# Sums over four partition groups: VectorE copies and additions in place of a TensorE product with ones

### What is the reference?

```python
def rmsnorm(x, g):
    y = x * lax.rsqrt(jnp.mean(x * x, axis=-1, keepdims=True) + EPS)
    return y * g

def reference(x, ...):
    for i in range(2):
        h = rmsnorm(x, pre_norm[i])      # the sums of squares in question
        if i == 0:   # proj = h @ w_in (1024 x 3072), gated conv and pooling, then @ w_out
            m = even_layer(h, ...)
        else:        # u, v, z = h @ w_in; u * (tril(w_s) layernorm(v) + b) * silu(z), @ w_out
            m = odd_layer(h, ...)
        x = x + rmsnorm(m, post_norm[i])
    return x
```

### What was edited?

The product, its semaphore and its units of `psG` go. VectorE copies the four groups' partial sums side by side onto partitions 0 to 31 and adds them. GpSimd adds EPS and takes the power on those 32 partitions. In a new unit `vb`, VectorE copies the factors to the other three groups, and ScalarE's `pre` waits for that. In the list `ssum` and `var` move in some places, and `vb` stands ahead of the first `pre` that needs it.

```diff
@@ _order(), layer 0, steps 2 to 7 @@
-            st += [("A", k, 1)] + nxt(("pre", 0), ("pre", 1)) + [("conv", k, 1)]
+            st += [("A", k, 1)] + nxt(("vb", 0), ("pre", 0), ("pre", 1)) + [("conv", k, 1)]
...
-            st += prv(("pst", 2)) + mid3 + nxt(("pre", 2), ("pre", 3)) + [("B", k, 2)]
+            st += prv(("pst", 2)) + mid3 + nxt(("vb", 1), ("pre", 2), ("pre", 3)) + [("B", k, 2)]
@@ _order(), the other steps of layer 1 @@
-            st += [("H", k, 0), ("pst", p, 1)] + mid2 + [("S", k, 0), ("yh", k, 0)] + nxt(("pre", 0))
+            st += [("H", k, 0), ("pst", p, 1)] + mid2 + [("S", k, 0), ("yh", k, 0)] + nxt(("vb", 0), ("pre", 0))
...
-            st += [("S", k, 4), ("H", k, 4), ("yh", k, 4)] + nxt(("pre", 2))
+            st += [("S", k, 4), ("H", k, 4), ("yh", k, 4)] + nxt(("vb", 1), ("pre", 2))
@@ TensorE @@
-                elif kind == "ssum":
-                    if k == NPE and j == 0:
-                        e.wait_ge(s_blk, 16)
-                    e.wait_ge(a_sq, nSq["sq", k, 2 * j + 1])
-                    bank_free(s, "q")
-                    e.matmul(out=bank(s, "q")[:, 0:8], lhsT=blk, rhs=c_ss(k, 8 * j, 8 * j + 8), start=True,
-                             stop=True).then_inc(p_ss, 1)
@@ ScalarE @@
                     if k >= NPE:
+                        e.wait_ge(d_vb, 3 * (2 * (k - NPE) + j // 2 + 1))
@@ VectorE @@
-                if kind == "var" and k >= NPE:
-                    lo, hi = vcols(k, j)
-                    e.wait_ge(p_ss, 2 * (k - NPE) + j + 1)
-                    e.tensor_scalar(out=c_var(k, lo, hi), in0=bank(("ssum", k, j), "q")[:, 0:8], scalar1=EPS,
-                                    scalar2=None, op0=ALU.add).then_inc(d_var, 1)
+                if kind == "ssum":
+
+                    n = 2 * (k - NPE) + j
+                    if n > 1:
+                        e.wait_ge(d_var, n - 1)
+                    e.wait_ge(a_sq, nSq["sq", k, 2 * j + 1])
+                    for a in range(4):
+                        e.tensor_copy(out=gat[0:32, n % 2, a, :], in_=c_ss(k, 8 * j, 8 * j + 8)[32 * a:32 * a + 32, :]
+                                      ).then_inc(d_gat, 1)
+                    e.wait_ge(d_gat, 4 * (n + 1))
+                    e.tensor_reduce(out=c_var(k, 8 * j, 8 * j + 8)[0:32, :],
+                                    in_=gat[0:32, n % 2, :, :].rearrange("p a c -> p c a"),
+                                    axis=mybir.AxisListType.X, op=ALU.add).then_inc(d_var, 1)
+                elif kind == "vb":
+
+                    e.wait_ge(g_r, nVar["var", k, j])
+                    for a in (1, 2, 3):
+                        i = e.tensor_copy(out=c_r(k, 8 * j, 8 * j + 8)[32 * a:32 * a + 32, :],
+                                          in_=c_r(k, 8 * j, 8 * j + 8)[0:32, :])
+                        i.then_inc(d_vb, 1)
@@ GpSimd @@
                     else:
                         e.wait_ge(d_var, nSum1["var", k, j])
-                    e.tensor_tensor(out=c_r(k, lo, hi), in0=c_var(k, lo, hi), in1=neghalf(hi - lo),
-                                    op=ALU.pow).then_inc(g_r, 1)
+                        e.tensor_scalar(out=c_var(k, lo, hi)[0:32, :], in0=c_var(k, lo, hi)[0:32, :], scalar1=EPS,
+                                        scalar2=0.0, op0=ALU.add, op1=ALU.add).then_inc(g_eps, 1)
+                        e.wait_ge(g_eps, nVar[s])
+                        e.tensor_tensor(out=c_r(k, lo, hi)[0:32, :], in0=c_var(k, lo, hi)[0:32, :],
+                                        in1=neghalf(hi - lo)[0:32, :], op=ALU.pow).then_inc(g_r, 1)
```

More of the change, by code:

```diff
@@ L88, in _order @@
             st += [("pst", p, 1)] + mid2 + [("B", k, 1)] + nxt(("ssum", 0), ("var", 0), ("sq", 2))
-            st += [("A", k, 2)] + nxt(("sq", 3), ("pre", 0), ("pre", 1)) + [("out", p, 2), ("pvar", p, 2), ("conv", k, 2)]
-            st += [("pst", p, 2)] + mid3 + nxt(("tr", 0)) + [("B", k, 2)] + nxt(("ssum", 1), ("var", 1), ("tr", 1))
+            st += [("A", k, 2)] + nxt(("sq", 3), ("vb", 0), ("pre", 0), ("pre", 1)) + [("out", p, 2), ("pvar", p, 2), ("conv", k, 2)]
+            st += nxt(("ssum", 1), ("var", 1)) + [("pst", p, 2)] + mid3 + nxt(("tr", 0)) + [("B", k, 2)] + nxt(("vb", 1), ("tr", 1))
             st += [("A", k, 3)] + nxt(("pre", 2), ("pre", 3), ("tr", 2), ("tr", 3), ("gm", 0))
@@ L122, in _order @@
             st += [("S", k, 0), ("yh", k, 0), ("pst", p, 1)] + mid2 + [("wout1", k, 0)]
-            st += [("S", k, 1), ("H", k, 1), ("yh", k, 1), ("wout1", k, 1)] + nxt(("sq", 2))
-            st += [("S", k, 2), ("H", k, 2), ("yh", k, 2), ("wout1", k, 2)] + nxt(("ssum", 0), ("var", 0), ("sq", 3))
+            st += [("S", k, 1), ("H", k, 1)] + nxt(("ssum", 0), ("var", 0)) + [("yh", k, 1), ("wout1", k, 1)] + nxt(("sq", 2))
+            st += [("S", k, 2), ("H", k, 2), ("yh", k, 2), ("wout1", k, 2)] + nxt(("sq", 3), ("vb", 0))
             st += [("out", p, 2), ("pvar", p, 2)] + nxt(("pre", 0), ("pre", 1)) + [("pst", p, 2)] + mid3 + [("wout1", k, 3)]
             st += [("S", k, 3), ("H", k, 3), ("yh", k, 3)] + nxt(("tr", 0), ("ssum", 1), ("var", 1))
[L127 to L130, removed]
+            st += [("S", k, 4), ("H", k, 4), ("yh", k, 4)] + nxt(("vb", 1), ("pre", 2), ("pre", 3), ("tr", 1))
+            st += [("S", k, 5)] + nxt(("tr", 2)) + [("H", k, 5), ("yh", k, 5)]
+            st += [("out", p, 3), ("pvar", p, 3)] + nxt(("tr", 3)) + [("pst", p, 3)]
+            st += [("S", k, 6), ("H", k, 6), ("yh", k, 6)] + nxt(("gm", 0))
             st += [("S", k, 7), ("H", k, 7), ("yh", k, 7)]
@@ L219, in build_nc @@
         cst2 = sb("cst2_sb", [128, NA2], F32)
+        gat = sb("gat", [32, 2, 4, 8], F32)
         onesf = sb("onesf", [128, 128], F32)
@@ L244, in build_nc @@
             sem(n) for n in ("pool_eps", "half_done", "warm_done", "ones_done", "zeroed", "rcnt_done", "ident_done", "masked", "rowsums", "cterm_done")]
-        p_tr, p_ch, p_ss, p_fold, p_v, p_sv, p_out = [
-            sem(n) for n in ("pe_tr", "pe_chunk", "pe_ss", "pe_fold", "pe_v", "pe_sv", "pe_out")]
+        p_tr, p_ch, p_fold, p_v, p_sv, p_out = [
+            sem(n) for n in ("pe_tr", "pe_chunk", "pe_fold", "pe_v", "pe_sv", "pe_out")]
         a_table, a_sq, a_xs, a_fold, a_xa, a_za, a_xp, a_zp, a_vn, a_zh, a_po = [
@@ L252, in build_nc @@
         d_var, d_xs, d_hT, d_halo, d_h, d_g, d_c1, d_c2, d_xh, d_sum, d_pool, d_edge, d_yb, d_bn, d_agg, \
-            d_lnv, d_nm, d_sv, d_uz, d_pv, d_to, d_pg, d_tr, d_gm = [
+            d_lnv, d_nm, d_sv, d_uz, d_pv, d_to, d_pg, d_tr, d_gm, d_gat, d_vb = [
                 sem(n) for n in ("dve_var", "dve_xs", "dve_hT", "dve_halo", "dve_h", "dve_g", "dve_c1", "dve_c2",
                                  "dve_xh", "dve_sum", "dve_pool", "dve_edge", "dve_yb", "dve_bn", "dve_agg",
-                                 "dve_lnv", "dve_nm", "dve_sv", "dve_uz", "dve_pv", "dve_to", "dve_pg", "dve_tr", "dve_gm")]
+                                 "dve_lnv", "dve_nm", "dve_sv", "dve_uz", "dve_pv", "dve_to", "dve_pg", "dve_tr", "dve_gm", "dve_gat", "dve_vb")]
         g_r, g_c0, g_ya, g_lr, g_yh, g_pr, g_add = [
@@ L299, in build_nc @@
         parts = {"A": ("xa", "gc", "za", "gb"), "B": ("xp", "zp"), "fold": ("f0", "f1"), "V": ("v0", "v1"), "H": ("z", "u"),
-                 "S": ("s",), "tr": ("t",), "ssum": ("q",), "setup1": ("r0", "r1")}
+                 "S": ("s",), "tr": ("t",), "setup1": ("r0", "r1")}
         units, nCh = [], {}
@@ L434, in released @@
                     e.wait_ge(d_hT, nHT[q])
-                elif part == "q":
-                    e.wait_ge(d_var, nSum1["var", q[1], q[2]])
                 elif part == "r0":
@@ L620, in _ @@
                     rows = HAL if k < 0 else 128
+                    xi = xs[(nXs["sq", k, j] - 1) % 4]
                     e.wait_ge(g_r, nVar[var_of(k, j)])
-                    xi = xs[(nXs["sq", k, j] - 1) % 4]
                     if k >= NPE:
+                        e.wait_ge(d_vb, 3 * (2 * (k - NPE) + j // 2 + 1))
                         for g in range(4):
@@ L952, in _ @@
                         e.wait_ge(g_eps, nVar[s])
+                        e.tensor_tensor(out=c_r(k, lo, hi), in0=c_var(k, lo, hi), in1=neghalf(hi - lo),
+                                        op=ALU.pow).then_inc(g_r, 1)
                     else:
                         e.wait_ge(d_var, nSum1["var", k, j])
-                    e.tensor_tensor(out=c_r(k, lo, hi), in0=c_var(k, lo, hi), in1=neghalf(hi - lo),
-                                    op=ALU.pow).then_inc(g_r, 1)
+                        e.tensor_scalar(out=c_var(k, lo, hi)[0:32, :], in0=c_var(k, lo, hi)[0:32, :], scalar1=EPS,
[3 more added lines that the diff above has]
+                                        in1=neghalf(hi - lo)[0:32, :], op=ALU.pow).then_inc(g_r, 1)
                 elif kind == "A" and k >= 0:
```

### What did one profiled run look like?

One profiled execution on the slowest core, in us unless ns is written; L12 is line 12 of the kernel. 1 busy time (PEld: TensorE's weight loads), 2 busy tenths in 40 slices (PEclk: granted clock), 3 DMA queues, 4 the chain that ended last, 5 costly groups with the idle time before them and its releaser, 6 DMA issues.

```text
span 941.5 us, 16121 instructions; the slowest of 8 cores (938.7 to 941.5 us)
## 1 busy us (share of the span) xinstructions
PE 922.2 (98%) x4666; PEld 436.0 (46%) x4666; DVE 589.7 (63%) x993; ACT 426.7 (45%) x1103; POOL 430.8 (46%) x375
## 2 busy tenths in 40 slices
PE   5999999999999999999999999999999999999997
PEld 3544444444444444444444444444444444444443
DVE  3485687968868786786845555464555645555435
ACT  4363545454454535545264354544545355353312
POOL 6342434554343444436536363544535535355342
PEclk9999999999999999999999999999999999999999
DMA  9998344496233352524979434233243324441152
GB/s 181 189 193 219 112 118 135 107 171 187 68 135 107 96 134 92 176 69 108 223 163 188 148 113 134 83 120 112 92 134 126 99 90 114 111 135 46 57 146 112
DMA packets 62022, 121.05 MB, mean 129 GB/s; under 512 B 6624, under 2 KB 35680, under 8 KB 61936
## 3 DMA queue, kind: packets, MB, share of 16 engines
q1 hardware_dynamic: 53024, 103.10, 36.6%
q0 software_dynamic: 8912, 16.91, 12.3%
HBM read 103.34 MB, written 33.55 MB: 145 GB/s over the span
## 4 chain that ended last, share of the span: by engine, by line
PE 94%; DMA 2%; DVE 1%; issue 1%; ACT 1%; POOL 0%; DVEq 0%; SPq 0%; POOLq 0%; ACTq 0%
PE psG L446 57%; PE psO L589 22%; PE psG L546 12%; PE psG L559 2%; DMA Win<-win 1%; PE psG L589 1%; DMA ring<-x 1%; DVE tmpw L798 0%; PE psG L523 0%; ACT xs L625 0%; DVE hT L732 0%; DVE hT L752 0%; PE psG L533 0%; PE psG L568 0%; POOL small L955 0%
## 5 line engine op out<-in xcount | busy, mean ns | idle before, releaser
L446 PE MATMUL psG<-hT,Win 128*128 128x512 bf16 (+1 forms) x2592 | 571.7, 377 | 3.7 <-DMA Win<-win 2.8
L446 PEld LDWEIGHTS psG<-hT,Win 128*128 128x128 bf16 x2592 | 251.3, 98 | 288.4 <-issue 6.9
L991 POOL TENSOR_TENSOR ring<-ring,tmpo 128x1024 f32<-128x1024 f32 x60 | 147.9, 2465 | 84.2 <-DVE tmpo L920 84.2
L700 ACT ACTIVATE tmpo<-psO 128x1024 f32<-128x1024 f32 x60 | 61.2, 1020 | 122.9 <-PE psO L589 122.8
L589 PE MATMUL psO<-Wout,yT 128*128 128x512 bf16 x512 | 115.7, 379 | 0.0
L985 POOL TENSOR_TENSOR small<-small 128x1 f32<-128x1 f32 x64 | 42.9, 670 | 157.1 <-DVE small L896 154.2
L546 PE MATMUL psG<-Wv,hT 128*128 128x512 bf16 x512 | 113.1, 379 | 0.2 <-DVE tmpa L851 0.2
L625 ACT ACTIVATE xs<-ring,small 128x256 bf16<-128x256 f32 x224 | 93.5, 497 | 26.3 <-POOL small L955 26.3
L589 PE MATMUL psO<-Win,yT 128*128 128x512 bf16 x464 | 104.9, 379 | 0.0
L673 ACT ACTIVATE vbuf<-psG,small 128x512 bf16<-128x512 f32 x64 | 46.3, 773 | 119.3 <-DVE small L836 119.3
L980 POOL TENSOR_TENSOR yT<-tmpa,tmps 128x512 bf16<-128x512 f32 x64 | 80.7, 1271 | 32.9 <-DVE tmps L842 32.5
(11 more groups left out here) (87 smaller groups left out, 778.4 us busy)
## 6 DMA issues: line engine op xcount, KB each, us to landing
ring<-x SPq DMA_DIRECT2D x72, 512.0 KB, 5.2
ring<-x SPq DMA_DIRECT2D x224, 128.0 KB, 4.1
x<-ring SPq DMA_DIRECT2D x32, 512.0 KB, 3.8
out<-ring SPq DMA_DIRECT2D x31, 512.0 KB, 2.8
Win<-win POOLq DMA_DIRECT2D x8, 512.0 KB, 13.3
Win<-winz POOLq DMA_DIRECT2D x8, 512.0 KB, 14.0
Wout<-wout POOLq DMA_DIRECT2D x4, 512.0 KB, 21.5
Wv<-winv POOLq DMA_DIRECT2D x4, 512.0 KB, 15.5
```

What stands on the lines that cost most here:

```text
L446: i = e.matmul(out=dst, lhsT=Win[:, slot, dk, :], rhs=rhs[:, dk, :], start=(dk == 0), stop=(dk == 7))
L700: e.activation(out=tmpo[nOut[s] % 2][:, :], in_=pso(k, j), func=AF.Square, scale=RD, accum_out=c_pss(k, j)).then_inc(a_po, 1)
L991: e.tensor_tensor(out=x_in[:, :], in0=x_in[:, :], in1=tmpo[n % 2][:, :], op=ALU.add).then_inc(g_add, 1)
```

### How long did it take before?

| | |
|---|---|
| Time, three runs | 943.84 us lowest, 1021.27 us median, 1055.78 us highest |
| Profiled execution | 943.01 us, span of the slowest core 941.5 us |
| TensorE matmul | 922.2 us busy, 98% |
| VectorE | 589.7 us busy, 63% |
| ScalarE | 426.7 us busy, 45% |
| GpSimd | 430.8 us busy, 46% |
| Chain that ended last | TensorE 94%, DMA 2%, VectorE 1%, ScalarE 1%, issue 1% |

### What happened to the run time?

Run time went up by 7.2%.

The kernel became slower by 7.2%: 1012.89 us in the median of six executions, against 945.33 us for the kernel before; the ratio is 1.0718, with a 95% interval of 1.0699 to 1.0738. (The median of 1021.27 us in the table of before came from three executions, two of them disturbed by a lower granted clock on some cores; ratios leave such executions out.)

A forecast was written before the change was run, and what follows sets the result against it. The prediction took TensorE to bound the kernel. From the lowest measured time, 943.84 us, it took 4 us off for the products and gave back one for stray waits: 941 us, between 935 and 953.

The forecast's parts named there:

- TensorE bounds the kernel, and only a new wait of it can cost: TensorE, busy throughout 240 to 480 us: the end moves only by what leaves its stream or a new wait.
- The 28 products leave, 0.14 us each, 4 us in all: TensorE's products with the block of ones: each frees about 0.14 us, together 4 us, 0.4% of the time.
- The price of the new instructions: VectorE, per half tile: eight small instructions at 0.156 us, 1.25 us, with handovers about 1.5 us, 28 times.
- ScalarE should hardly wait: ScalarE's scaling, already behind GpSimd's power: three VectorE copies come between, some microseconds later in its order; hardly any wait.
- 31 to 38 us more of VectorE's time: VectorE's net added time over the run; its share of the first layer rises from 75% to about 80%.
- The gain multiply into the next tile's buffer is the tightest deadline: Gain multiply into hT at 236.56 us, beside a 16-matmul B unit of about 3.45 us before the next tile's first read.
- a delay of 1.5 us fits: Ahead of the next tile's first read of hT: even 1.5 us of delay on VectorE fits in about 3.45 us.
- The strongest way to a slower kernel: VectorE late in layer 1: bank releases and gain multiply slip about 31 us, 975 us; slower by over 2%: 0.08.

### Why was the prediction wrong?

The kernel took 1012.89 us, 7.2% more, where 941 us was forecast, between 935 and 953. The main cause: VectorE's new copies from SBUF to SBUF stand still (are held) while GpSimd executes, and ScalarE must wait for them before it scales the next tile. Of the 196 copies, 61 took over 0.3 us, and each of these ended within 0.04 us of the end of a GpSimd instruction. With all the copies made as additions over an axis of one element, at the same places and with the same waits, the kernel took 954.93 us in place of 1012.89, a ratio to the kernel before of 1.0127 in place of 1.0718: more than four fifths of the loss.

- **TensorE bounds the kernel, and only a new wait of it can cost.** Right as a frame. It is what happened: TensorE's idle time rose from 19.3 to 65.3 us.

- **The 28 products leave, 0.14 us each, 4 us in all.** Read from the distance of starts; no run took them away by themselves, so the gain stays an estimate. It could be no more than a few microseconds against 68 us.

- **The price of the new instructions: 0.156 us each, as for the addition they replace.** This is the step that failed, together with what was concluded from it, that ScalarE should hardly wait. The addition replaced read PSUM; seven of the eight new instructions are copies with source and target in SBUF. At their least the factors' copies took 0.160 us and the gathering copies (those of the four partial sums) 0.151 us, just the price forecast. In the mean they took 0.701 and 0.332 us, at most 2.30 and 1.99 us, because GpSimd's additions and products (2.35 us for 128x1024) ran at that time. I forecast 31 to 38 us more of VectorE's time; it was 89 us (678.5 against 589.7). With GpSimd's long addition cut into four pieces and nothing of VectorE changed, the longest factor copy fell to 1.17 us and the kernel to 981.85 us. The Trainium skill, in "SBUF — State Buffer", section "Who interferes with whom", says that a VectorE copy in a mode that uses two ports and a GpSimd instruction exclude one another, and that the later one stands still for the whole instruction, while an addition along an axis never contends on this chip. The traces agree, though none tells the mode of a copy: the factors' copies reached 2.30 us where they stood beside GpSimd's 2.35 us, and the 84 additions in their place took 150 to 156 ns, all of them, although 78 ran wholly beside a GpSimd instruction. In one thing they go further: one gathering copy was held for 1.99 us over two entries of GpSimd's queue, a DMA issue of 0.76 us and a product of 1.28 us.

- **The trace of before showed it, and I read past it.** Its group of 128x516 additions on VectorE with both inputs in SBUF had a mean of 2.28 us for what took 0.70 us in the group of 128x520. One pair of them ran for 3.46 us from 99.61 us on, beside a GpSimd addition that ran from 99.05 to 101.73 us. A mean three times that of a like group points to a hold, not to work. With GpSimd's long addition cut into four pieces, the mean of the 128x516 group fell from 2.28 to 1.10 us.

- **ScalarE should hardly wait, since its scaling comes later in the list.** Wrong: ScalarE waited 175.8 us for the copies, against 26.3 us for the power before. But a wait of ScalarE in itself is nearly free here. With the sum on TensorE again and one short VectorE instruction in place of the copies it waited 75.9 us, and the kernel took 945.81 us, 0.2% more than before.

- **The gain multiply into the next tile's buffer is the tightest deadline, and a delay of 1.5 us fits.** In the kernel before it did begin about 3.4 us ahead of need at that boundary of two tiles; the delay assumed was wrong. It was reckoned on VectorE's order alone. In the chain of the kernel after, the path goes through three engines: held copy, ScalarE's scaling of 3.30 us, the evacuation of a bank that stands behind it, VectorE's work on that bank, then transposes and gain multiply. At the boundary near 254 us TensorE waited 3.21 us for it, 27.0 us over the whole run against 0.2 us before, and behind that wait had its clock at 1.2 GHz from 256.4 to 259.0 us. TensorE was busy for 23 us more over the run, a third of the loss, which the prediction had no term for. The mean granted clocks, 0.973 against 0.997, account for it by an estimate of 24 us.

- **The strongest way to a slower kernel: VectorE has no room for the new work, 975 us.** The side was right, the mechanism was not. Releases of banks did slip, TensorE waited 15.5 us for them in layer 1, but not for want of room on VectorE: with the copies alone no such wait was over 0.6 us. With the sum on TensorE, the same copies, held about as long (0.675 and 0.331 us in the mean), and VectorE busy for 677.8 us, but nobody waiting for them, the kernel took 950.33 us, 7 us more. The load alone is not what costs. With the one wait of ScalarE added to that kernel it took 987.47 us. Wait 2 us, copies 7 us, both 44 us: the effects do not add. TensorE's own wait for the gain multiply was 0.4 us with the wait alone, 3.5 us with the copies alone and 20.3 us with both, so each alone stays nearly inside the slack ahead of TensorE's deadlines and the two together do not.

What stays open: how the last 1.3% with no copies left divides (the wait, the places in the list, the longer way of the sum over two engines), and how the 23 us between the kernel with copies and wait but the sum on TensorE (ratio 1.0471) and the change as it is (1.0718) divide. What is known of the gathering copies is their worth in a kernel whose factor copies were already additions: 5 us (960.27 to 954.93 us).

### What carries over to other kernels?

Before VectorE is given small copies from SBUF to SBUF in a kernel whose GpSimd is busy, ask what GpSimd executes at that moment: a copy of 8 values per partition cost up to 2.30 us. An addition over an axis of length one did the same here in 0.15 us and was never held. And price a new instruction on a chain by who waits for it and what stands behind that waiter in its order: the same held copies cost 7 us where nobody waited, and 44 us with one wait.

### What was not expected of the hardware?

- One copy was held for 1.99 us over a DMA issue of GpSimd (0.76 us) and the product behind it (1.28 us), and for 1.98 us over such a pair in the run with the addition in pieces, so the hold can outlast one instruction.
- GpSimd's power over 32 partitions took as long as over 128: 1657 ns in the median for 32x8 (1761 ns in the mean), 1657 ns in the mean for 128x8 in the kernel before. Cutting the partitions to a quarter gained nothing.
- After about 3.2 us without a matmul TensorE took up work at a granted clock of 1.00, up to 255.6 us; only then the clock fell, to 0.50 from 256.4 to 259.0 us, while TensorE was busy.
